# Modulation weights split between the first stage and the input projection

**Profile.** The page is one execution under the profiler, slowest core; times in us unless marked ns, Lnnn a source line. Parts: engine busy times, 40 slices in busy tenths (PEclk is TensorE's granted clock), DMA queues, the critical chain, the costliest instruction groups (busy, mean ns, idle before and its releaser), DMA issues. The chain is left out here.

```text
span 1747.4 us, 24708 instructions
## 1 busy us (share of the span) xinstructions
PE 1467.8 (84%) x8729; PEld 1188.4 (68%) x8729; DVE 1074.2 (61%) x1495; ACT 717.6 (41%) x1238; POOL 570.3 (33%) x832
## 2 busy tenths in 40 slices
PE   4749999599794689999999999599954999999953
PEld 1338887588563678999999988345543787777741
DVE  1358888506255456666666655456636988887846
ACT  1241111111143355555455432222311888877733
POOL 0052122200005666666655620211101344444310
PEclk9779999799855799999999999699965999999986
DMA  9911110201323333233232220531132899999926
GB/s 364 352 37 49 36 36 25 72 25 52 106 121 76 76 70 71 61 82 73 70 75 67 68 57 16 201 134 61 55 148 110 299 384 363 371 355 346 349 84 273
DMA packets 205099, 247.61 MB, mean 142 GB/s; under 512 B 79060, under 2 KB 161848, under 8 KB 192184
## 3 DMA queue, kind: packets, MB, share of 16 engines
q1 hardware_dynamic: 193840, 224.48, 37.8%
q0 software_dynamic: 9664, 17.32, 2.7%
q10 hardware_dynamic: 1480, 4.31, 0.6%
HBM read 212.33 MB, written 51.55 MB: 151 GB/s over the span
## 5 line engine op out<-in xcount | busy, mean ns | idle before, releaser
L554 DVE SCALAR_TENSOR_TENSOR kvr<-zp,convw,kvr 128x1024 f32 (+1 forms) x96 | 140.5, 1464 | 12.7 <-DVE kvr L554 1.1
L472 PE MATMUL psZ<-hl,wh 128*128 128x512 f32 (+1 forms) x360 | 125.3, 348 | 0.0
L438 POOL TENSOR_TENSOR wl<-wr,wh 128x1024 fp32r<-128x1024 f32 x15 | 39.9, 2657 | 240.0 <-ACT wh L496 240.0
L1676 PE MATMUL ps6Y<-wo,oT 128*128 128x512 f32 x256 | 113.4, 601 | 3.3 <-issue 2.2
L627 PE MATMUL psA<-wa,hT 128*128 128x256 f32 x512 | 112.8, 384 | 2.9 <-DMA wa<-in_w_in 2.9
L627 PEld LDWEIGHTS psA<-wa,hT 128*128 128x128 f32 x512 | 98.7, 193 | 17.0 <-DMA wa<-in_w_in 3.3
L2158 PE MATMUL ps8G<-whi,hgTh 128*128 128x512 f32 x264 | 107.8, 408 | 0.9 <-DVE wgul L2264 0.9
L2160 PE MATMUL ps8G<-whi,hgTl 128*128 128x512 f32 x264 | 104.9, 397 | 0.0
L2159 PE MATMUL ps8G<-wgul,hgTh 128*128 128x512 f32 x264 | 104.9, 397 | 0.0
L2264 DVE TENSOR_TENSOR wgul<-wgu,whi 128x2048 fp32r<-128x2048 f32 x33 | 75.8, 2296 | 43.3 <-ACT whi L2211 43.3
L1251 DVE COPY_PREDICATED xl<-cst,ps5T 128x256 f32<-128x256 uint32 x120 | 52.8, 440 | 68.2 <-PE ps5T L1051 68.2
(11 more groups left out here) (359 smaller groups left out, 4048.2 us busy)
## 6 DMA issues: line engine op xcount, KB each, us to landing
wgu<-in_w_gate SPq DMA_DIRECT2D x33, 1024.0 KB, 7.4
wgu<-in_w_up SPq DMA_DIRECT2D x33, 1024.0 KB, 16.1
wd<-in_w_down SPq DMA_DIRECT2D x33, 1024.0 KB, 17.1
wm<-in_w_mod SPq DMA_DIRECT2D x12, 2048.0 KB, 15.2
scratch_low<-lTe SPq DMA_DIRECT2D x40, 256.0 KB, 2.3
lTa<-scratch_low SPq DMA_DIRECT2D x40, 256.0 KB, 2.9
yp<-scratch_ypair SPq DMA_DIRECT2D x16, 512.0 KB, 10.3
wr<-in_w_in SPq DMA_DIRECT2D x15, 512.0 KB, 4.0
```

The costliest lines, as they stand in the source:

```text
L472: pe.matmul(psZ[b][:, q, at:at + n], wh[b][:, k, :], lo, start=False, stop=False)
L554: ins = dve.scalar_tensor_tensor(out=og, in0=src, scalar=w, in1=og, op0=ALU.mult, op1=ALU.add)
L1676: last = pe.matmul(psY[:, n, :], oT[t % 2][:, k, :], wo[:, k, n * 512:(n + 1) * 512], start=(k == 0), stop=(k == KT - 1))
```

**Starting point.**

| | before |
|---|---|
| median of 3 launches | 1745.47 us (1744.7 to 1750.76) |
| profiled execution, its own time | 1749.22 us |
| its span | 1747.4 us |
| mean granted TensorE clock | 0.904 of full speed |
| busy: TensorE, VectorE, ScalarE, GpSimd | 84%, 61%, 41%, 33% |
| first stage | 0 to 101 us |
| second stage | 102 to 331 us |
| third stage begins | 332 us |

**Computes.**

```python
shift1, scale1, gate1, shift2, scale2, gate2 = adaln(c[:, None, :], w_mod, b_mod, 6)   # silu(c) @ w_mod + b_mod, split in 6
cshift1, cscale1 = adaln(c_ctx, w_mod, b_mod, 2)                                     # the context needs the first two only
h_ctx = modulate(rms_norm(ctx, g_pre1), cshift1, cscale1)                            # h * (1 + scale) + shift
h = modulate(rms_norm(x, g_pre1), shift1, scale1)
z = h @ w_in                             # 1024 -> 2944 columns
rkv = grid_dwconv(z[..., OFF_K:OFF_WD], conv_rkv, width)        # 3x3 depthwise, 12 of the column tiles
out_a = chunk_gmlp(z[..., OFF_U:OFF_VA], z[..., OFF_VA:], ...)  # gelu, layer norm, spatial mixing by w_spatial
...      # recurrent mixing, output projection, gate1, then the experts with shift2, scale2, gate2
```

**Modification.** The first stage keeps seven blocks of `w_mod` (28 of the 48 rows of 128) and computes `g1` and the first two parts of `mod` after four of them. Token tiles are loaded beside blocks 0 to 2, and the order on TensorE and VectorE is written out. The other five blocks are ten pieces of 256 columns, each loaded (1 MB) and multiplied inside one of the first ten tiles of the projection; ScalarE copies the row out, and TensorE turns it in the next tile. The first tile of the projection is computed in heads of 256 tokens, its weight's low part is made by VectorE instead of GpSimd, and ScalarE converts the first head ahead of that weight. The third stage's first quarter of weights is loaded during the projection, and `w_spatial` is loaded and transposed later. Cut to its core:

```diff
+        NEARLY = 7
+                wa0 = sb(head, "wa0", [P, KT, 256])
-                    NM = 6 * D // 512
+                    NM = NEARLY
 # first stage, SyncE
-                            if n in (1, 2, 3):
-                                tokens(*parts[n - 1], s_x[n - 1])
+                            if n < 3:
+                                tokens(*parts[n], s_x[n])
 # first stage, TensorE
-                        for n in range(NM):
+                        modulation(0)
+                        modulation(1)
+                        turn_row(0)
+                        pe.wait_ge(s_rows, 12 * 16)
+                        for z, m in enumerate((80, 108, 40)):
+                            last = pe.transpose(psV[:, z, 0:m], rows[0:m, z, :], ident[0:m, 0:m])
+                        last.then_inc(s_vt, 1)
+                        for t in range(0, 3):
+                            turn(t)
+                        modulation(2)
+                        turn_row(1)
+                        for t in range(3, 6):
+                            turn(t)
+                        modulation(3)
+                        turn_row(2)
+                        turn_row(3)
+                        for t in range(6, TT):
+                            turn(t)
+                        for n in range(4, NM):
                             modulation(n)
-                            if n:
-                                turn_row(n - 1)
-                            if n >= 3:
-                                turn(n - 3)
-                        turn_row(NM - 1)
-                        turn(TT - 1)
+                            turn_row(n)
 # projection, SyncE
+                    heads = ((0, 256), (256, 256), (512, 256), (768, 256), (1024, 256))
+                        def load_both(i, first):
+                            load(i, first)
+                            for b in range(2):
+                                if not first:
+                                    sp.wait_ge(s_pw, 2 * i + b - 1)
+                                src = wmod[:, :, bass.ds((4 * NEARLY + 4 * i + 2 * b) * P, 256)]
+                                sp.dma_start(wq[b][:, :, :], src).then_inc(s_wq[b], 16)
...
+                        sp.wait_ge(s_pw, NPIECE)
+                        sp.dma_start(wa0[:, :, :], win[:, :, OFF_U + AW:OFF_U + AW + 256]).then_inc(s_w0, 16)
 # projection, TensorE: fold_row(f) waits for s_mr, piece goes between the first and second part of a tile
+                        def piece(i, b, first):
+                            f = 2 * i + b
+                            if not (first and b == 0):
+                                fold_row(f - 1)
+                            else:
+                                pe.wait_ge(s_wz, 1)
+                            pe.wait_ge(s_wq[b], 16 * (i + 1))
+                            for k in range(KT):
+                                q = 32 * (k % 4)
+                                last = pe.matmul(psW[q:q + 2, :], cs[:, :, k], wq[b][:, k, :], start=(k < 4), stop=(k >= 4))
+                            last.then_inc(s_pw, 1)
 # projection, ScalarE, behind the spread of a tile
+                                if more:
+                                    act.wait_ge(s_pw, f + 1)
+                                    if not (first and b == 0):
+                                        act.wait_ge(s_pq, f)
+                                    act.activation(mrow[:, :], psW[:, :], ACT.Copy).then_inc(s_mr, 1)
 # projection, VectorE
+                            if q == 1:
+                                dve.wait_ge(s_wh, 1)
+                                dve.tensor_tensor(wl[0][:, :, :], wr[0][:, :, :], wh[0][:, :, :].bitcast(F32),
+                                                  ALU.subtract).then_inc(s_wl, 1)
 # third stage
-                    wa = [sb(c3, f"wa{i}", [P, KT, 256]) for i in range(2)]
+                    wa = [wa0, sb(c3, "wa1", [P, KT, 256])]
-                        pe.wait_ge(s_ws, 16)
-                        for g in range(8):
-                            last = pe.transpose(psT[:, g // 4, g % 4, :], ws[:, g, :], ident)
-                        last.then_inc(s_wst, 1)
                         for n in range(4):
+                            if n == 3:
+                                pe.wait_ge(s_ws, 16)
+                                for g in range(8):
+                                    last = pe.transpose(psT[:, g // 4, g % 4, :], ws[:, g, :], ident)
+                                last.then_inc(s_wst, 1)
```

More of the change, by code:

```diff
@@ L173, in program @@
         eps = sb(top, "eps", [P, 4])
+        cs = sb(top, "cs", [P, 2, KT])
+        wmod = a["w_mod"][0].rearrange("(p k) n -> p k n", k=KT)
         SH1, SC1, GT1, SH2, SC2, GT2 = (i * KT for i in range(6))
+        NEARLY = 7
         vt_at = -(-nc.sbuf_base // 32) * 32
@@ L185, in program @@
             with head:
+                wa0 = sb(head, "wa0", [P, KT, 256])
+                lw_at = -(-nc.sbuf_base // 32) * 32
                 lw = sb(head, "lw", [P, NTOK])
@@ L193, in program @@
                     cc = sb(c1, "cc", [P, 2, KT])
-                    cs = sb(c1, "cs", [P, 2, KT])
                     rows = sb(c1, "rows", [P, 3, P])
@@ L215, in program @@
                         sem(c1, n) for n in ("s_ssq", "s_rstd", "s_xn", "s_xt", "s_evA", "s_evV", "s_eps", "s_act", "s_dve"))
-                    NM = 6 * D // 512
-                    wmod = a["w_mod"][0].rearrange("(p k) n -> p k n", k=KT)
+                    NM = NEARLY
                     block = c1.enter_context(nc.Block())
@@ L271, in _ @@
                         pe.wait_ge(s_eps, 1)
-                        for n in range(NM):
-                            modulation(n)
-                            if n:
-                                turn_row(n - 1)
-                            if n >= 3:
-                                turn(n - 3)
[L278 to L282, removed]
-                        turn_row(NM - 1)
-                        turn(TT - 1)
+                        modulation(0)
[17 more added lines that the diff above has]
+                        for n in range(4, NM):
+                            modulation(n)
+                            turn_row(n)
                     @block.scalar
@@ L356, in out, with row @@
                             dve.tensor_copy(hT[:, KT // 2:, t * P:(t + 1) * P], psX[t % 2][:, KT // 2:, :]).then_inc(s_evV, 1)
-                        for n in range(NM):
+                        def row(n):
                             dve.wait_ge(s_mm, n + 1)
@@ L362, in _ @@
                             dve.tensor_copy(mrow[n % 2][:, :], psW[n % 2][:, :]).then_inc(s_mrow, 1)
[L363 to L375, removed]
+                        row(0)
+                        row(1)
+                        dve.wait_ge(s_vt, 1)
+                        ch.link(dve.tensor_copy(vec1[:, :], psV[:, 0, 0:80]))
+                        ch.link(dve.tensor_copy(convw[:, :, :].rearrange("p a b -> p (a b)"), psV[:, 1, 0:108]))
+                        ch.link(dve.tensor_copy(vec3[:, :], psV[:, 2, 0:40]))
+                        norm(0)
+                        norm(1)
+                        for t in range(0, 2):
+                            out(t)
+                            norm(t + 2)
+                        row(2)
+                        for t in range(2, 6):
+                            out(t)
+                            norm(t + 2)
+                        row(3)
+                        dve.wait_ge(s_mt, 4)
                         for z in range(2):
-                            ch.link(dve.tensor_tensor(mod[:, :, z], psM[:, :, z], vec1[:, 0:48], ALU.add))
+                            last = dve.tensor_tensor(mod[:, 0:GT1, z], psM[:, 0:GT1, z], vec1[:, 0:GT1], ALU.add)
+                            ch.link(last)
                         for z in range(2):
@@ L382, in _ @@
                         dve.tensor_copy(eps[:, 3:4], eps[:, 0:1]).then_inc(s_mod, 1)
-                        out(TT - 1)
+                        for t in range(6, TT):
+                            out(t)
+                            if t + 2 < TT:
+                                norm(t + 2)
+                        row(4)
                         dve.wait_ge(s_evV, TT)
@@ L388, in _ @@
                                                   mod[:, SH1 + k, z:z + 1], ALU.mult, ALU.add)
+                            if k == KT // 2:
+                                row(5)
+                        row(6)
+                        dve.wait_ge(s_mt, NM)
+                        dve.tensor_tensor(mod[:, GT1:4 * NM, 0], psM[:, GT1:4 * NM, 0], vec1[:, GT1:4 * NM], ALU.add)
                 with ExitStack() as c2:
@@ L399, in program @@
                     hx = sb(c2, "hx", [P, KT // 2, NTOK], F32R)
+                    NPIECE = 10
+                    wq = [wa0, nc.alloc_sbuf_tensor_at("wq1", [P, KT, 256], F32, offset=lw_at)]
+                    mrow = sb(c2, "mrow", [P, 256])
```

(86 more changed lines are left out.)

**Forecast.** The prediction took the first stage as bound by DMA at 387 GB/s, with projection and seam also deciding. First stage 33 us less, projection 4 more, seam 8 less: 37 us less, 1708.5 us, range 1699 to 1722.

**Outcome.** The edit saved 2.3% of the run time.

| | before | after |
|---|---|---|
| median of 4 launches each, same chip | 1745.09 us (1744.29 to 1750.76) | 1709.62 us (1703.10 to 1710.98) |
| ratio after / before | | 0.9773, 95% interval 0.9749 to 0.9797 |
| span of the profiled execution | 1747.4 us | 1707.3 us |
| mean granted TensorE clock | 0.904 | 0.917 |

The account below looks back on a forecast made before the run.

Parts of the forecast that it names:

- the bytes: First stage, bound by DMA: five of twelve weight blocks leave, 10.5 MB at 387 GB/s, 27 us less.
- The tail: End of the first stage: token tiles turned earlier, so scaling overlaps blocks five to seven; 6 of the stage's 33 us.
- The pieces: Projection, TensorE: five moved blocks return as ten pieces, 1.5 us each, about 15 us in all.
- Their net cost: Projection: pieces' 15 us less savings from an earlier first tile and filled waits, about 4 us more.
- an earlier first tile: Start of the projection: narrower heads and the weight subtraction moved to VectorE save about 6 us.
- waits that TensorE had before: Projection: VectorE's taps held TensorE back a little; pieces fill those 5 us of waits.
- The seam: Between projection and third stage: early load starts the first product near 332 instead of 340.8; 9 us less, minus 1.
- the spatial transposes: Third stage: they now stand among the products and cost 1 us.
- The rival: Projection: pieces wait mid-tile for ScalarE's copy; 5 us at nine tiles gives back 45 us, 1754 us; chance of slower 0.02.

**Why the prediction was right, and where its terms were off.**

**The main cause is the bytes.** The first stage was bound by its weight stream, at 387 GB/s. Putting seven instead of twelve blocks of modulation weights there took away 10.5 MB. With all twelve in front in the new order of work, the stage ended at 91.3 us; with seven, at 63.3. That is 28.0 us, against a forecast of 27 from that rate; four executions with seven blocks ended the stage at 62.2 to 63.4 us, so the term is good to about 1 us. The HBM Reference of the Trainium skill, section "Specifications (TRN2)", gives about 358 GB/s as the share of a core whose neighbour streams too, and says that a core streaming alone measures well above it. The 387 GB/s here, of a core alone, lie above that share. By the share the term would have been an estimated 29 us.

**The tail was sized too small: 9.7 us, not 6.** The forecast said that with token tiles turned early, scaling would overlap the last blocks, and it put 6 us on what came behind the last block. The mechanism held: ScalarE's 6.60 us of scaling moved from 94.4 us, behind the last block, to 52.7. With twelve blocks still in front the new order alone moved the stage's end from 101.0 to 91.3, although the weight stream dried up at about 84 us in both. I had counted only the scaling itself; the transposes and the small rows of the last blocks, which stood between the last block's matmuls (88.1 us) and that scaling, came off the path as well. From the start of those matmuls to the end of the stage passed 12.9 us before and 4.0 in the new order, and the matmuls themselves began 0.8 us earlier.

**The pieces were priced right.** Each of the ten pieces of modulation weights that the projection now carries was forecast at 1.5 us, half of what a block's own rows showed; the time of a tile rose by 1.53 us, from 13.95 to 15.48. Issuing a piece's matmuls twice lengthened a tile by another 0.83 us and the projection by 7.4 us, so TensorE paces it from the third tile on. No piece made TensorE wait for its load.

**Their net cost was 5.7 us and not 4, because the two savings set against them were each a little smaller.** The forecast was 15 us for pieces, minus 6 for an earlier first tile, minus 5 for waits that TensorE had before; the projection became 5.7 us longer (219.0 to 224.7). With the first tile computed in its three wide parts again, the second tile ended 5.4 us later, not 6: the narrow heads bring the first matmul 7.8 us forward, but the next tile still waits for GpSimd, which makes its weight behind its subtractions and clearings. The filled waits are what is left by subtraction: 15.3 - 5.4 - 5.7 = 4.2 us, not 5.

The traces show where pieces cost nothing. With all ten taken out of the projection again and all twelve blocks in front, it was only 9.6 us shorter, not 15. The second tile ended 42.4 us after the first stage without its pieces and 42.5 with them: TensorE waited for GpSimd either way, 2.50 us without and 1.25 with. The six pieces of the next tiles cost 9.2 us. The last two cost almost nothing, because without them TensorE ran up against VectorE's taps through two hops (ScalarE's spread waits for taps; the next weight's split stands behind the spread) and idled 3.05 us. Behind both gaps it ran its matmuls at nearly half speed for about 3 us. The kernel before has the later gap too (timeline, TensorE):

```profile
279.00 0.50 PE L471 MATMUL psZ<-hv,wh 128*128 128x512 f32 x1 [3.31 <-POOL wl L438]
```

The cheap place for new TensorE work was thus partly time that TensorE had lost anyway.

**The seam came out as forecast, but from two sources.** The third stage's first weights are now loaded during the projection, and 9 us had been forecast from that, minus 1 for the spatial transposes that now stand among the products. 9.0 us were won between the last matmul of the projection and the first product of the third stage, and the transposes took 1.04 us. Loading the first weights at the start of the stage again lengthened TensorE's idle time there by only 5.4 us. The other 3.6 come from taking the spatial weights out of the queue ahead of them, a share that the forecast gave wholly to the early load.

**The rival did not come.** Each piece could have waited in mid-tile for ScalarE's copy of the row before it, 5 us at nine tiles. The trace shows a single wait of 1.4 us, at the last row, which is turned at the start of the next tile and not in its middle: the copy takes 0.39 us and is made near the start of the next tile, some 5 us before it is needed (at 90.0 us for a use at 95.6).

**That the total came so close is partly luck.** In sum the traces show 37.7 - 5.7 + 9.0 - 1.1 = 39.9 us, where 33 - 4 + 8 = 37 were forecast: the first stage gave 4.7 us more and the projection cost 1.7 more. The medians show 35.5, so the measured 1709.6 us lie 1.1 from the forecast of 1708.5 although the terms lay further off. The gap between traces and medians is within the spread of launches, as the later stages of the same code differed by up to 9 us between executions (1278.7 to 1287.8 us from the third stage's store to the end).

**What to carry to other kernels.**

Where work streams weights through a stage bound by DMA and its result is needed much later, try it in a stage that is bound by an engine and has DMA time to spare. Price what it gives by its bytes (here 28 us) and what it takes by its engine time (1.53 us a piece, ten pieces), and look for waits in the receiving stage that it can fill. When a stage is bound by a stream, measure how long it goes on after the stream has dried up (some 17 us here), since a better order can shorten it without moving a byte (by 9.7 us here). When a load is made earlier at a seam between stages, look also at what stands ahead of it in the queue. Judge changes of a few us by the position of an event in two traces rather than by total times.

**What the runs showed of the hardware.**

VectorE's subtraction for 256 tokens took 1.22 us while GpSimd was idle or just starting, and about 3.2 us each (9.56 for three) while GpSimd did the same kind of subtraction. GpSimd's took 2.42 us alone and about 3.2 beside VectorE (12.74 for four). Timeline of the kernel after:

```profile
66.27 2.42 POOL L491 TENSOR_TENSOR hl<-hT,hx 128x1024 fp32r<-128x1024 f32 x1 [65.83 <-ACT hx L576]
...
70.66 1.22 DVE L621 TENSOR_TENSOR hl<-hT,hv 128x1024 fp32r<-128x1024 f32 x1
71.46 12.74 POOL L491 TENSOR_TENSOR hl<-hT,hx 128x1024 fp32r<-128x1024 f32 x4 [2.77 <-ACT hx L576]
72.36 9.56 DVE L621 TENSOR_TENSOR hl<-hT,hv 128x1024 fp32r<-128x1024 f32 x3 [0.48 <-ACT hv L575]
```

The GPSIMD Engine Reference of the Trainium skill, section "1. Specifications", says that GpSimd shares its SBUF interfaces with VectorE, with contention for VectorE instructions that have two SBUF inputs; the rows agree. Splitting such work between both engines gained nothing here: a pair of subtractions takes both engines together about 3.2 us, and VectorE alone an estimated 2.44 (twice 1.22, from these rows). That VectorE alone would have been faster in the kernel was not tried.

The granted clock fell for 3 to 4 us behind some short waits of TensorE in the middle of dense work. With the projection's first tile computed in three wide parts again, a wait of 1.39 us at 231 us was followed by this (windows: busy of TensorE, granted clock, DMA share, GB/s):

```profile
224.00:232.00 8.00, 6.61 (x44) 1.00 0.13 38
232.00:236.00 4.00, 4.00 (x23) 0.57 0.02 4
236.00:244.00 8.00, 8.00 (x47) 1.00 0.24 67
```

That is close to the lower of the clock's two levels, 1.2 GHz of 2.4: from 232.3 to 235.7 us the matmuls of 256 columns started 0.21 us apart instead of 0.12, which cost 1.5 us. The same wait of about 1.4 us at the same place in the kernel after, with each piece's matmuls issued twice and with the first weights loaded late was followed by no such stretch. The longer waits inside the projection, 2.50 and 3.05 us with all twelve blocks in front and 3.31 us before, were each followed by one (granted clock 0.50 to 0.51 for some 3.3 us). Why it fell behind one short wait and not behind the others stays open.
